# One 512-column product of the rounded weights with both halves of the activations, in two gated feed-forward layers

## The chip, the core and the metric

One core of a Trainium2 chip runs the whole program. The metric is the device time of one execution in microseconds (us). Three runs of the kernel before gave 1236.71, 1239.26 and 1241.05 us, so a median of 1239.26 us.

## What is computed

The program is a chain of two blocks over 256 tokens of 1024 features in float32: a first block (attention and a mixture of 32 experts) and a second one, whose first and last parts are gated feed-forward layers ("ffn 0" and "ffn 1"), with a mixer between them. The change touches only the feed-forward layers:

```python
def swiglu(x, w_in, w_out):
    gate, up = jnp.split(x @ w_in, 2, axis=-1)      # w_in: 1024 x 5632
    return (jax.nn.silu(gate) * up) @ w_out         # w_out: 2816 x 1024
```

## The kernel before, in words

**Products in two parts.** A float32 product is made from operands cut in two: `high`, rounded to the type fp32r, and `rest`, what the rounding left. Each product is three matmuls: high by high, high by rest, rest by high (`product`, L2217 to L2219). The activations of a layer lie transposed in `hTh` and `hTl` (high and rest; 8 slices of 128 features by 256 tokens).

**Units and halves.** The gate and up weights of a layer come as 11 units (j = 0 to 10). A unit is 256 columns of gate and the same 256 of up, and is taken as two halves (f = 0, 1) of 128 + 128 columns. ScalarE (ACT) rounds a half of the weights (`wh`, L1218), VectorE (DVE) subtracts (`wl`, L1778), TensorE (PE) consumes it. There are three split buffers, so the split of a half waits until PE is done with the half three before. The layout "keep" of these buffers lies 8 elements beyond the layout "stream".

**Gate and up.** The weights are stationary (128 x 128) and the activations move past them (256 tokens). For each kind (gate, up) and each f there are 8 slices k of the features, three matmuls each, and the result for f stands in columns 256 f to 256 f + 255 of one PSUM bank. Only the first unit of ffn 1 is made the other way, by tokens (`unit_by_tokens`): its result is multiplied, and then transposed by PE into a bank named `actT`, from which ACT and DVE cut it in two.

**Behind each unit.** ACT makes silu of the gate bank (L1253), DVE multiplies by the up bank (L1819), ACT rounds the product (`high`, L1261), DVE subtracts (`rest`, L1831). `step` sets the order on both engines: first half of unit j + 2, then the silu or product of unit j, then the high or rest of unit j - 1, then the second half of unit j + 2.

**Banks.** `plan_banks` fixes which of the eight PSUM banks each result uses and so who waits for whom: `open_bank` makes PE wait until the last user of the bank has emptied it. Gate and up of unit j use banks 2 (j % 2) and 2 (j % 2) + 1, and `actT` bank 4.

**The start of ffn 0.** After the last group of experts PE adds their results (L2619), then runs 16 matmuls of an identity without a use (`keep_busy`, L2166), then for each token tile and half the four transposes of the normed activations (`turn`, L2175), as soon as DVE has written them. Meanwhile ACT and DVE do two norms in a row (`two_norms`): squares on ACT (L1012), roots, products on DVE (L1891). ACT and DVE then cut the transposed activations in two (L1241, L1801). A transpose of 84 rows of small parameters (`cols`, L2698) stands inside the first half of the first unit, and ACT copies it (L1268) behind the silu of that unit.

## Time and profile before

| | |
|---|---|
| median of three runs | 1239.26 us |
| the profiled execution | 1235.68 us |
| its span | 1234.0 us |
| PE busy | 1063.0 us, 86% |
| DVE busy | 510.6 us, 41% |
| ACT busy | 405.2 us, 33% |
| data moved | 357.13 MB, 289 GB/s over the span |

In a line of groups stand the line of the code, engine and operation, output and inputs, shapes, the count, and the busy time with the mean of one; then the idle time before them with its releaser. A matmul's duration of 281 ns is the time from its start to its modelled end; since matmuls overlap, the pace is read from the distance of two starts. In the timeline a row begins with start and duration in us, and idle time before it stands in brackets. In a row of windows each engine has its busy time and count; PEclk is the granted TensorE clock, 1.00 for 2.4 GHz and 0.50 for 1.2 GHz.

### The profile page before, as it was taken

What the parts mean: (1) busy time and instruction counts of PE and PEld (TensorE: products, weight loads), DVE (VectorE), ACT (ScalarE), POOL (GpSimd) and SP (SyncE); (2) the same over time, 40 slices, a digit from 0 to 9 for tenths busy, and PEclk for the clock granted to TensorE, in tenths of its full rate; (3) what the DMA queues carried; (4) which work ended last, traced back from release to release, by engine and by line L of the source; (5) the groups of instructions that cost most, each with busy time, mean ns of one, the idle gap of its engine ahead of it and who ended that gap; (6) DMA issues with size and microseconds to landing.
All of it is one profiled execution on the core that took longest, in us unless ns stands there. A gap on an engine that the chain in (4) does not pass through costs nothing.

```text
span 1234.0 us, 16450 instructions
## 1 busy us (share of the span) xinstructions
PE 1063.0 (86%) x7210; PEld 806.4 (65%) x7210; DVE 510.6 (41%) x618; ACT 405.2 (33%) x492; POOL 44.6 (4%) x73
## 2 busy tenths in 40 slices
PE   7999999665857382738899999999999999999998
PEld 6885693221313130313489999889988878999986
DVE  4554641120202020202075555466754887554544
ACT  3436741000100000000064344355645535534432
POOL 2001200000000000000010000000000320000000
PEclk9999999888778787969999999999999999999999
DMA  9999899999999999999985555465544356555530
GB/s 356 297 406 372 311 367 385 429 428 428 428 428 426 429 427 428 427 424 420 400 298 191 167 199 204 153 208 212 180 162 169 128 182 222 165 177 205 187 120 35
DMA packets 112822, 357.13 MB, mean 289 GB/s; under 512 B 8406, under 2 KB 55146, under 8 KB 98156
## 3 DMA queue, kind: packets, MB, share of 16 engines
q1 hardware_dynamic: 111116, 352.59, 74.0%
q10 hardware_dynamic: 1632, 3.45, 0.8%
q8 instruction: 59, 0.97, 0.3%
q14 instruction: 15, 0.12, 0.0%
HBM read 354.97 MB, written 1.05 MB: 289 GB/s over the span
## 4 chain that ended last, share of the span: by engine, by line
PE 70%; DMA 22%; DVE 3%; ACT 2%; issue 1%; SPq 1%; POOL 0%; DVEq 0%; ACTq 0%
PE psum L2217 17%; PE psum L2219 17%; PE psum L2218 17%; DMA spare<-in_moe_w_gate_dram 5%; DMA ring<-in_moe_w_down_dram 5%; DMA spare<-in_moe_w_up_dram 5%; DMA spare<-in_moe_w_down_dram 5%; PE psum L2563 4%; PE psum L2611 3%; DMA ring<-in_moe_w_up_dram 2%; PE psum L2550 2%; DMA ring<-in_sb_w_in_dram 1%; PE psum L2500 1%; PE psum L2619 1%; PE psum L2273 1%
## 5 line engine op out<-in xcount | busy, mean ns | idle before, releaser
L2217 PE MATMUL psum<-hTh,wh_keep 128*128 128x256 f32 x800 | 225.3, 282 | 0.6 <-DVE hTl L1801 0.6
L2218 PE MATMUL psum<-hTl,wh_keep 128*128 128x256 f32 x800 | 224.8, 281 | 0.0
L2219 PE MATMUL psum<-hTh,wl_keep 128*128 128x256 f32 x800 | 224.7, 281 | 0.0
L1778 DVE TENSOR_TENSOR wl_stream<-ring,wh_stream 128x2048 fp32r<-128x2048 f32 x52 | 119.8, 2311 | 108.7 <-ACT wh_stream L1218 108.5
L1778 DVE TENSOR_TENSOR wl_keep<-ring,wh_keep 128x2048 fp32r<-128x2048 f32 x49 | 111.9, 2291 | 105.8 <-ACT wh_keep L1218 105.8
L2217 PEld LDWEIGHTS psum<-hTh,wh_keep 128*128 128x128 f32 x800 | 150.7, 188 | 0.9 <-issue 0.8
L2218 PEld LDWEIGHTS psum<-hTl,wh_keep 128*128 128x128 f32 x800 | 150.8, 188 | 0.0
L2219 PEld LDWEIGHTS psum<-hTh,wl_keep 128*128 128x128 f32 x800 | 150.7, 188 | 0.0
L1218 ACT ACTIVATE wh_stream<-ring 128x2048 fp32r<-128x2048 f32 x52 | 99.4, 1916 | 150.6 <-PE psum L2219 150.6
L2563 PE MATMUL psum<-spare,m_xT 128*32 128x512 f32 x416 | 90.1, 668 | 58.0 <-DMA ring<-in_moe_w_up_dram 32.6
L1218 ACT ACTIVATE wh_keep<-ring 128x2048 fp32r<-128x2048 f32 x49 | 93.6, 1919 | 124.5 <-PE psum L2219 124.0
L2563 PE MATMUL psum<-ring,m_xT 128*32 128x512 f32 x352 | 97.1, 660 | 13.8 <-DMA ring<-in_moe_w_up_dram 12.5
L2217 PE MATMUL psum<-wh_stream,hTh 128*128 128x512 f32 (+1 forms) x256 | 98.0, 383 | 0.8 <-DVE wl_stream L1778 0.8
L2219 PE MATMUL psum<-wh_stream,hTl 128*128 128x512 f32 (+1 forms) x256 | 96.4, 377 | 0.0
L2218 PE MATMUL psum<-wl_stream,hTh 128*128 128x512 f32 (+1 forms) x256 | 96.3, 376 | 0.0
L1734 DVE TENSOR_TENSOR m_h<-m_sg,psum 128x512 f32<-128x512 f32 x8 | 8.2, 1027 | 201.5 <-PE psum L2563 167.5
L2563 PEld LDWEIGHTS psum<-spare,m_xT 128*32 128x32 f32 x416 | 24.0, 122 | 98.9 <-issue 96.4
L2611 PE MATMUL psum<-ring,m_sg 128*32 128x512 f32 x288 | 55.1, 741 | 33.0 <-DMA spare<-in_moe_w_down_dram 17.1
L1170 ACT ACTIVATE m_xT<-psum,ccol 128x128 f32<-128x128 f32 x32 | 12.0, 456 | 178.4 <-PE psum L2506 178.4
L2217 PE MATMUL psum<-wh_stream,actTh 128*128 128x512 f32 x176 | 68.7, 390 | 0.0
L2218 PE MATMUL psum<-wl_stream,actTh 128*128 128x512 f32 x176 | 68.5, 389 | 0.0
L2219 PE MATMUL psum<-wh_stream,actTl 128*128 128x512 f32 x176 | 68.5, 389 | 0.0
(374 smaller groups left out, 1655.5 us busy)
## 6 DMA issues: line engine op xcount, KB each, us to landing
ring<-in_ffn_w_in_dram SPq DMA_DIRECT2D x44, 1024.0 KB, 7.7
ring<-in_moe_w_down_dram SPq DMA_DIRECT2D x18, 2048.0 KB, 37.5
ring<-in_w_mix_in_dram SPq DMA_DIRECT2D x32, 1024.0 KB, 6.7
spare<-in_moe_w_up_dram SPq DMA_DIRECT2D x14, 2048.0 KB, 35.1
ring<-in_ada_w_dram SPq DMA_DIRECT2D x24, 1024.0 KB, 15.2
ring<-in_moe_w_gate_dram SPq DMA_DIRECT2D x12, 2048.0 KB, 33.2
spare<-in_moe_w_gate_dram SPq DMA_DIRECT2D x12, 2048.0 KB, 37.7
ring<-in_moe_w_up_dram SPq DMA_DIRECT2D x10, 2048.0 KB, 36.6
```

Source lines behind the costliest of these rows:

```text
L1170: last = a.activation(m_xT[:, c, :], psum[:, 1, P * (c - 4):P * (c - 4) + P], ACT.Identity, scale=expert_cols[:, 0, c:c + 1], bias=expert_ ...
L1218: a.activation(dst, src, ACT.Copy).then_inc(split_h, 1)
L1778: v.tensor_tensor(split_half(h, wl), raw_half(h), split_half(h, wh).bitcast(FP32), ALU.subtract)\
L2217: t.matmul(dst, sh, mh, start=first, stop=False, skip_group_check=True)
L2218: t.matmul(dst, sh, ml, start=False, stop=False, skip_group_check=True)
L2219: return t.matmul(dst, sl, mh, start=False, stop=final, skip_group_check=True)
L2273: last = t.matmul(b[CAP * e:CAP * e + CAP, :], crep[:, 4 * s + i, :], w[:, i, NB * h:NB * h + NB], start=(s == 0 and i < 2), stop=(s == 1 ...
L2500: last = t.matmul(psum[:, c // 4, P * (c % 4):P * (c % 4) + P], hn[:, tt, P * c:P * c + P], m_sel[:, tt].rearrange("p e s -> p (e s)"), st ...
L2550: last = t.matmul(psum[CAP * e:CAP * e + CAP, 4 + i, :], m_xT[:, k, CAP * e:CAP * e + CAP], w[e // 2][e % 2][kk], start=(k == 0), stop=(k ...
L2563: last = t.matmul(psum[CAP * e:CAP * e + CAP, 4 + i, :], m_xT[:, k, CAP * e:CAP * e + CAP], w[e][:, k, :], start=(k == 0), stop=(k == KD - 1))
L2611: last = t.matmul(psum[CAP * e:CAP * e + CAP, 6 + half, :], m_hT[:, f, CAP * e:CAP * e + CAP], w[e][:, f, NB * half:NB * half + NB], start ...
L2619: t.matmul(psum[:, 2 * tt + half, :], m_wT[:, tt, :], m_y[:, NB * half:NB * half + NB], start=not final, stop=True, skip_group_check=final ...
```

## The change

The parts `hTh` and `hTl` of the activations are laid side by side in one area `hT_parts` (slice k: 256 columns high, 256 columns rest). In the gate/up units that have weights as stationary operand (11 in ffn 0, 10 in ffn 1), the two matmuls with the rounded weights become one of 512 columns: it fills a whole bank, whose left half gets high by high and whose right half gets high by rest. The matmul with the rest of the weights adds into the right half. Every (kind, f) now has its own bank, so a unit uses four, and two units use all eight.

The two halves of a bank have to be added. ACT copies the right halves of two banks in one instruction (gate into `sil`, up into `prod`); DVE adds the left halves of both banks to it, again one instruction for gate and one for up; ACT makes silu in SBUF; DVE multiplies in SBUF. The rounded weights of these units lie in the "stream" layout, the rest in the "keep" layout. `actT` moves to bank 2. The `cols` transpose moves ahead of the first `turn`, behind `keep_busy`, which now has 15 matmuls instead of 16, and goes to bank 7; its copy on ACT stands ahead of `two_norms`. Two semaphores of loads are merged into one.

```diff
@@ plan_banks
-                plan.use(("actT",), bank=4)
+                plan.use(("actT",), bank=2)
             else:
-                plan.use(("gate", n, j), bank=2 * (j % 2))
-                plan.use(("up", n, j), bank=2 * (j % 2) + 1)
+                for f in range(2):
+                    for i, kind in enumerate(("gate", "up")):
+                        plan.use((kind, n, j, f), bank=4 * (j % 2) + 2 * i + f)
...
+    plan.use(("cols",), bank=7)
     transposes(2)
-    plan.use(("cols",), bank=4)
@@ areas
-        hTh = area("hTh", TAIL + 4 * HALF, KD, T, dt=F32R)
-        hTl = area("hTl", TAIL + 5 * HALF, KD, T, dt=F32R)
+        hT_parts = area("hT_parts", TAIL + 4 * HALF, KD, 2, T, dt=F32R)
+        hTh, hTl = hT_parts[:, :, 0, :], hT_parts[:, :, 1, :]
...
-            if unit[0] == "in" and unit[1:] != (1, 0):
+            if unit[0] == "in" and unit[1:] != (1, 0) and part is wl:
                 return kept[b].rearrange("p (k w n) -> p k w n", k=KD, w=2)
@@ ACT, silu(j)
-                    b = await_full(act, ("gate", n, j))
                     if j >= 2:
                         act.wait_ge(prod_s, n * n_in + j - 1)
-                    emptied(a.activation(sil[:, j % 2, :], b, ACT.Silu), ("gate", n, j))
+                        act.wait_ge(rest_s, n * n_in + j - 1)
+                    for i, (kind, dst) in enumerate((("gate", sil), ("up", prod))):
+                        await_full(act, (kind, n, j, 1))
+                        a.activation(by_k(dst[:, j % 2, :], 2), both_banks(j, i)[:, :, T:2 * T], ACT.Copy)\
+                         .then_inc(corr_s, 1)
+                    await_copied(act, ("gate", n, j, 1))
+                    a.activation(sil[:, j % 2, :], sil[:, j % 2, :], ACT.Silu).then_inc(silu_s, 1)
@@ ACT, start of ffn 0
             split_first(0)
+            b = await_full(act, ("cols",))
+            emptied(a.activation(cols, b[:, 0:84], ACT.Copy), ("cols",))
             two_norms()
@@ DVE, product(j)
-                    b = await_full(dve, ("up", n, j))
...
-                    emptied(v.tensor_tensor(prod[:, j % 2, :], sil[:, j % 2, :], b, ALU.mult), ("up", n, j))
+                    copied = 2 * (n * (n_in - 1) + j)
+                    for i, (kind, dst) in enumerate((("gate", sil), ("up", prod))):
+                        dve.wait_ge(corr_s, copied + i + 1)
+                        part = by_k(dst[:, j % 2, :], 2)
+                        emptied(v.tensor_tensor(part, both_banks(j, i)[:, :, 0:T], part, ALU.add), (kind, n, j, 1))
...
+                    dve.wait_ge(silu_s, n * (n_in + 1) + j + 1)
+                    v.tensor_tensor(prod[:, j % 2, :], sil[:, j % 2, :], prod[:, j % 2, :], ALU.mult).then_inc(prod_s, 1)
@@ PE, start of ffn 0
-            keep_busy(psum[:, 7, :], 16)
+            keep_busy(psum[:, 7, :], 15)
+            pe.wait_ge(colrow_s, 48)
+            b = open_bank(pe, ("cols",))
+            filled(t.transpose(b[:, 0:84], rows84, ident[0:84, 0:84]), ("cols",))
@@ PE, ffn(n)
+                            b = open_bank(pe, (kind, n, j, f))
                             for k in range(KD):
-                                last = product(banks[i][:, T * f:T * f + T], (uh[:, k, i, :], ul[:, k, i, :]),
-                                               (hTh[:, k, :], hTl[:, k, :]), k == 0, k == KD - 1)
+                                t.matmul(b, uh[:, k, i, :], hT_parts[:, k].rearrange("p a n -> p (a n)"),
+                                         start=(k == 0), stop=False, skip_group_check=True)
+                                last = t.matmul(b[:, T:2 * T], ul[:, k, i, :], hTh[:, k, :],
+                                                start=False, stop=(k == KD - 1), skip_group_check=True)
+                            filled(last, (kind, n, j, f))
```

How the instructions stand now, at three places. First ACT at the start of ffn 0, before (L1228 rounds the first gate weights, L1012 are the squares of the norms, L1027 and L1029 their roots):

```order
L1228 ACTIVATE wh_keep_108<-ring 128x8x128 [waits first_gate_landed,moe_used]
L1012 ACTIVATE squares_of,ss<-psum 128x512 [waits x_times_gain] x2
L1012 ACTIVATE squares_of,ss<-x 128x1024 [waits ss_ready]
L1027 ACTIVATE rs<-ss,rs 128x1 [waits x_inverse_mean,act_steps]
L1029 ACTIVATE ss<-rs 128x1
L1012 ACTIVATE squares_of,ss<-psum 128x1024 [waits x_times_gain]
```

and the same place of the changed kernel (`small<-psum` is the copy of `cols`):

```order
L1235 ACTIVATE wh_stream_100<-ring 128x8x128 [waits first_gate_landed,moe_used]
L1299 ACTIVATE small<-psum 128x84 [waits bank7_full]
L1019 ACTIVATE squares_of,ss<-psum 128x512 [waits x_times_gain] x2
L1019 ACTIVATE squares_of,ss<-x 128x1024 [waits ss_ready]
L1034 ACTIVATE rs<-ss,rs 128x1 [waits x_inverse_mean,act_steps]
L1036 ACTIVATE ss<-rs 128x1
L1019 ACTIVATE squares_of,ss<-psum 128x1024 [waits x_times_gain]
```

The copy of `cols` has come in ahead of the squares, and it waits for PE.

Second, PE at the same time, of the changed kernel (L2633 adds the experts' results, L2180 is `keep_busy`, L2654 the transpose of `cols`, L2189 the first `turn`):

```order
L2633 MATMUL psum<-m_xT,m_wT 128x512 [waits moe_y_gated] x2
L2633 MATMUL psum<-m_xT,m_wT 128x512 x2
L2180 MATMUL psum<-ident 128x128 x15
L2654 MATMUL psum<-ident,rows_70 128x84 [waits bank7_free,colrows_landed]
L2180 MATMUL psum<-ident 128x128 [waits bank4_free]
L2180 MATMUL psum<-ident 128x128
L2189 MATMUL psum<-ident,hn 128x128 [waits hn_ready]
L2189 MATMUL psum<-ident,hn 128x128 x3
```

The transpose stands behind the 15 matmuls without a use.

Third, unit 2 of ffn 1 on PE. Before, at its first matmul (L2217 to L2219 are one product in three matmuls; buffer 109 is the last half of unit 1, buffer 110 the first of unit 2):

```order
L2218 MATMUL psum<-hTl,wh_keep_109 128x256
L2219 MATMUL psum<-hTh,wl_keep_112 128x256
L2217 MATMUL psum<-hTh,wh_keep_110 128x256 [waits split_rest,bank1_free,bank0_free]
L2218 MATMUL psum<-hTl,wh_keep_110 128x256
L2219 MATMUL psum<-hTh,wl_keep_113 128x256
```

Both banks of the unit were opened there, and `actT` was in neither. Of the changed kernel, inside the first half of the same unit, from the last matmul of gate to the second slice of up:

```order
L2710 MATMUL psum<-hT_parts,wl_keep_113 128x256
L2708 MATMUL psum<-hT_parts,wh_stream_102 128x512 [waits bank2_free]
L2710 MATMUL psum<-hT_parts,wl_keep_113 128x256
L2708 MATMUL psum<-hT_parts,wh_stream_102 128x512
L2710 MATMUL psum<-hT_parts,wl_keep_113 128x256
```

The first matmul of up now waits for bank 2, whose last user is `actT`. What empties it is the last of these on DVE (L1830 are the two sums of unit 1, L1835 its product, L1840 the rest of unit 0 out of `actT`):

```order
L1789 TENSOR_TENSOR wl_keep_112<-ring,wh_stream_101 128x2048 [waits split_high]
L1830 TENSOR_TENSOR sil<-psum,sil 128x512 [waits corrections_copied]
L1830 TENSOR_TENSOR prod<-psum,prod 128x512 [waits corrections_copied]
L1835 TENSOR_TENSOR prod<-sil,prod 128x512 [waits bank5_free,bank7_free,gate_silu]
L1840 TENSOR_TENSOR actTl<-psum,actTh 128x512 [waits act_high]
```

It stands behind the sums and the product of unit 1, as it stood behind the one product of unit 1 before.

## Rows read from the trace of the kernel before

**Rows 1.** Windows: busy us and count by engine, clock, DMA share, GB/s

```profile
655.00:675.00 20.00, 20.00 (x171) 20.00 (x170) 11.58 (x10) 7.12 (x8) 0.00 (x0) 1.00 0.52 162
1120.00:1160.00 40.00, 40.00 (x340) 40.00 (x339) 20.09 (x14) 17.45 (x15) 0.00 (x0) 1.00 0.52 188
1180.00:1200.00 20.00, 20.00 (x90) 16.57 (x89) 9.17 (x4) 6.79 (x4) 0.00 (x0) 1.00 0.40 151
```

**Rows 2.** Timeline (start us, us), PE, gate/up unit of ffn 1

```profile
1089.73 0.28 PE L2219 MATMUL psum<-hTh,wl_keep 128*128 128x256 f32 x1
...
1109.96 0.28 PE L2219 MATMUL psum<-hTh,wl_keep 128*128 128x256 f32 x1
```

**Rows 3.** Timeline, PE, down projection of ffn 1

```profile
1184.76 0.39 PE L2219 MATMUL psum<-wh_stream,actTl 128*128 128x512 f32 x1
...
1204.93 0.39 PE L2218 MATMUL psum<-wl_stream,actTh 128*128 128x512 f32 x1
```

**Rows 4.** Timeline, PE, first projections of the program

```profile
43.97 0.28 PE L2218 MATMUL psum<-ehTl,ewh 128*128 128x256 f32 x1
...
56.93 0.28 PE L2219 MATMUL psum<-ehTh,ewl 128*128 128x256 f32 x1
```

**Rows 5.** Timeline, PE, start of ffn 0

```profile
621.32 4.18 PE L2166 MATMUL psum<-ident 128*128 128x128 f32 x36
...
625.33 0.60 PE L2175 MATMUL psum<-ident,hn 128*128 128x128 f32 x4
...
626.74 0.66 PE L2175 MATMUL psum<-ident,hn 128*128 128x128 f32 x4
...
628.90 0.36 PE L2217 MATMUL psum<-hTh,wh_keep 128*128 128x256 f32 x1 [0.62 <-DVE hTl L1801]
...
631.82 0.24 PE L2698 MATMUL psum<-ident,rows 84*128 84x84 f32 x1
```

**Rows 6.** Timeline, ACT, start of ffn 0

```profile
619.76 0.60 ACT L1012 ACTIVATE squares_of<-psum 128x512 f32<-128x512 f32 x1 [0.90 <-DVE x L1868]
```

**Rows 7.** Timeline, DVE, start of ffn 0

```profile
625.93 1.41 DVE L1891 SCALAR_TENSOR_TENSOR hn<-x,rs,gain 128x512 f32<-128x512 f32 x2
627.27 2.68 DVE L1801 TENSOR_TENSOR hTl<-psum,hTh 128x512 fp32r<-128x512 f32 x4
```

**Rows 8.** Line L1268 (min/median/max ns)

```profile
L1268 ACT ACTIVATE small<-psum x1: 238/238/238, 643.0 to 643.0; 128x84 f32<-128x84 f32 x1
```

**Rows 9.** Timeline, ACT, end of unit 1 and end of unit 2 of ffn 1

```profile
1065.97 1.92 ACT L1218 ACTIVATE wh_keep<-ring 128x2048 fp32r<-128x2048 f32 x1 [4.26 <-PE psum L2219]
1067.80 0.58 ACT L1253 ACTIVATE sil<-psum 128x512 f32<-128x512 f32 x1
...
1077.33 1.92 ACT L1218 ACTIVATE wh_keep<-ring 128x2048 fp32r<-128x2048 f32 x1 [3.82 <-PE psum L2219]
```

**Rows 10.** Timeline, DVE, after unit 1 of ffn 1

```profile
1067.92 2.29 DVE L1778 TENSOR_TENSOR wl_keep<-ring,wh_keep 128x2048 fp32r<-128x2048 f32 x1 [3.89 <-ACT wh_keep L1218]
1070.13 0.68 DVE L1819 TENSOR_TENSOR prod<-sil,psum 128x512 f32<-128x512 f32 x1
1070.96 0.69 DVE L1826 TENSOR_TENSOR actTl<-psum,actTh 128x512 fp32r<-128x512 f32 x1
```

**Rows 11.** Groups of DVE by line: a product with both operands in SBUF

```profile
L2095 DVE TENSOR_TENSOR zu<-zu,zv 128x512 f32<-128x512 f32 x4 | 2.8, 689 | 3.4 <-ACT zv L1364 3.4
```

**Rows 12.** Windows in the stage of the experts

```profile
239.00:242.00 3.00, 3.00 (x16) 0.68 (x12) 0.00 (x0) 0.00 (x0) 0.00 (x0) 0.50 1.03 437
243.00:246.00 3.00, 3.00 (x32) 0.95 (x28) 0.00 (x0) 0.00 (x0) 0.00 (x0) 1.00 1.00 426
318.50:324.00 5.50, 5.48 (x28) 1.36 (x32) 0.00 (x0) 0.00 (x0) 0.00 (x0) 0.50 1.01 426
567.00:569.50 2.50, 0.00 (x0) 0.00 (x0) 1.21 (x3) 0.00 (x0) 0.00 (x0) 1.00 1.01 413
570.50:573.50 3.00, 3.00 (x16) 3.00 (x15) 0.17 (x1) 0.00 (x0) 0.00 (x0) 0.50 1.04 431
```

More of the change, by code:

```diff
@@ L417, in build_program @@
             "gain_sg_landed", "out_stored"))
-        gain_in = {i: sem(f"gain_landed{i}") for i in (4, 5, 7)}
+        gain_in = {i: sem(f"gain_landed{i}") for i in (4, 5)}
         gain_rows_in, gain_spread, gain_filled = sem("gain_rows_landed"), sem("gain_spread"), sem("gain_filled")
@@ L466, in build_program @@
         main, over = Experts("moe", 0), Experts("over", RING_A)
-        first_rows_used, tok_s = sem("first_rows_used"), sem("token_silu")
+        first_rows_used, silu_s = sem("first_rows_used"), sem("gate_silu")
+        corr_s = sem("corrections_copied")
         over_done, first_gate_in = sem("over_done"), sem("first_gate_landed")
@@ L487, in bank, with both_banks @@
             return psum[:, uses[name][0], :]
+        def both_banks(j, i):
+            return psum[:, 4 * (j % 2) + 2 * i:4 * (j % 2) + 2 * i + 2, :]
         def open_bank(pe, name):
@@ L588, in build_program @@
                 bank_name = None
-                if unit[0] == "in" and i == 1:
-                    bank_name = ("tok", 1) if unit[1:] == (1, 0) else ("up", unit[1], unit[2])
+                if unit[0] == "in" and unit[1:] != (1, 0):
+                    bank_name = ("up", unit[1], unit[2], i)
+                elif unit[0] == "in" and i == 1:
+                    bank_name = ("tok", 1)
                 elif unit[0] == "down" and unit[2] == n_out - 1:
@@ L1265, in beside @@
                 def beside(j):
-                    if n == j == 0:
-                        b = await_full(act, ("cols",))
-                        emptied(a.activation(cols, b[:, 0:84], ACT.Copy), ("cols",))
-                    elif n == 0 and j == 1:
+                    if n == 0 and j == 1:
                         act.wait_ge(if_s, 48)
@@ L1402, in _ @@
             act.wait_ge(gg_s, NT)
-            act.dma_start(gain1, row(final2_g)).then_inc(gain_in[7], 16)
+            act.dma_start(gain1, row(final2_g)).then_inc(gain_in[5], 16)
             step(mix0 + 16)
@@ L1814, in product @@
                         return
-                    await_copied(dve, ("gate", n, j))
-                    b = await_full(dve, ("up", n, j))
-                    if j >= 2:
-                        dve.wait_ge(rest_s, n * n_in + j - 1)
-                    emptied(v.tensor_tensor(prod[:, j % 2, :], sil[:, j % 2, :], b, ALU.mult), ("up", n, j))
-                    await_copied(dve, ("up", n, j))
-                    dve.sem_inc(prod_s, 1)
+                    copied = 2 * (n * (n_in - 1) + j)
[3 more added lines that the diff above has]
+                        emptied(v.tensor_tensor(part, both_banks(j, i)[:, :, 0:T], part, ALU.add), (kind, n, j, 1))
+                    for kind in ("gate", "up"):
+                        await_copied(dve, (kind, n, j, 1))
+                        dve.sem_inc(bank_free[uses[kind, n, j, 0][0]], 1)
+                    dve.wait_ge(silu_s, n * (n_in + 1) + j + 1)
+                    v.tensor_tensor(prod[:, j % 2, :], sil[:, j % 2, :], prod[:, j % 2, :], ALU.mult).then_inc(prod_s, 1)
                 def rest(j):
@@ L2151, in _ @@
             ffn(1)
-            dve.wait_ge(gain_in[7], 16)
+            dve.wait_ge(gain_in[5], 32)
             for tt in range(NT):
@@ L2679, in ffn @@
                         continue
-                    banks = [open_bank(pe, (kind, n, j)) for kind in ("gate", "up")]
                     for f in range(2):
@@ L2687, in ffn @@
                                 pe.wait_ge(split_l, 1)
+                            b = open_bank(pe, (kind, n, j, f))
                             for k in range(KD):
-                                if j == f == i == 0 and k % 4 == 0:
+                                if n == j == f == i == 0 and k % 4 == 0:
                                     await_hT(2, k // 4)
-                                last = product(banks[i][:, T * f:T * f + T], (uh[:, k, i, :], ul[:, k, i, :]),
-                                               (hTh[:, k, :], hTl[:, k, :]), k == 0, k == KD - 1)
-                            if f == 1:
-                                filled(last, (kind, n, j))
-                            if n == j == f == i == 0:
-                                pe.wait_ge(colrow_s, 48)
-                                b = open_bank(pe, ("cols",))
-                                filled(t.transpose(b[:, 0:84], rows84, ident[0:84, 0:84]), ("cols",))
+                                t.matmul(b, uh[:, k, i, :], hT_parts[:, k].rearrange("p a n -> p (a n)"),
[3 more added lines that the diff above has]
+                            filled(last, (kind, n, j, f))
                         half_done(h, last)
@@ L2735, in ffn @@
                             half_done(h, last)
-            keep_busy(open_bank(pe, ("gate", 0, 0)), 1)
+            keep_busy(open_bank(pe, ("gate", 0, 0, 0)), 1)
             def turns_of_second_tile(i, tt, k):
```

4 lines of the change are left out of this document (2 added, 2 removed).

## The prediction

> **What bounds the kernel now.** I read the busy slices first, then windows of the two feed-forward layers, then the timelines around their starts. In the gate/up units PE is busy all the time at the full clock, while DVE and ACT are at about half and the DMA share is 0.52 [rows 1]. The reader should see there that nothing but PE sets the pace, so a shorter stream of matmuls is won in full, and every microsecond that PE has to wait is lost in full. The same holds for the down projection (third row of [rows 1]). What can make PE wait is read from the places where it waits for one result: the start of ffn 0, where its first product is released by DVE's last cut of the transposed activations [rows 5, 7], and the first units of ffn 1, where banks change their use [rows 9, 10].
>
> **The stream of matmuls.** The pace is the distance of starts. 172 matmuls of 256 columns stand between 1089.73 and 1109.96 us: 20.23 / 171 = 118.3 ns each [rows 2]. 90 of 512 columns stand between 1184.76 and 1204.93 us: 20.17 / 89 = 226.6 ns [rows 3]. Per slice k, PE now issues three of 256 columns, 354.9 ns, and will issue one of 512 and one of 256, 344.9 ns. That is 10.0 ns for each slice. There are 21 units (11 + 10) x 2 halves x 2 kinds x 8 slices = 672 of them: **-6.7 us**. The streamed columns are the same 768, so what goes is only the fixed part of one instruction (118.3 - 106.7 = 11.6 ns at 2.4 GHz), and 512 columns cost 1.7 ns more of it. The stationary operand now comes from the layout without the shift of 8 elements, and the trace has 256-column products with unshifted weights only in the first projections: 110 between 43.97 and 56.93 us, 118.9 ns [rows 4], 0.6 ns more. Over 1344 matmuls that would be at most 0.8 us back. I take 0, since the moved-past operand of [rows 3] is unshifted as well, and keep -5.9 as the upper end. At the lower end the fixed part might go without the 1.7 ns: -7.8 us.
>
> The Trainium skill (TensorE: Matmul & The Clock Gate, section "Back-to-back issue gap") gives an isolated warm gap of N / 2.4 + 2.5 ns, so that a matmul saved would be worth 2.5 ns and the sum here 1.7 us. The rows disagree, 11.6 ns of fixed part at 256 columns [rows 2], and the measurement decides.
>
> **The sums behind each unit.** ACT gets two copies of 128 x 512 out of PSUM, each like its silu, 0.58 us [rows 9]; DVE gets two sums of a PSUM and an SBUF operand, 0.68 us like its product [rows 10], and its product has both operands in SBUF now, 0.69 us [rows 11]. That is 1.2 us on ACT and 1.4 us on DVE per unit, where a unit takes PE 1077.33 - 1065.97 = 11.36 us [rows 9] and DVE is busy 11.58 of 20 us at most [rows 1]. PE's work hides it: a bank of unit j is wanted again by unit j + 2, which starts a whole unit after j has ended, and the sums are done some 5.7 us after the end (worked out below). The cut of the second half of unit j + 2 is delayed on both engines by about half a microsecond, but PE wants it some 16 us after the end of unit j and it is there after about 10. The loads wait for the cuts, and the DMA engines have half their time free. I cost all this at **0**; without the cover it would be 2.6 us x 21, but nothing in the trace takes the cover away in the steady units.
>
> **The start of ffn 0.** Here cover is missing. The copy of `cols` stands ahead of the squares on ACT and needs PE's transpose, which stands behind 15 matmuls without a use. In the trace the 16 and the two of the first `turn` are 36 records from 621.32 to 625.33 us [rows 5], 0.223 us for each matmul, so 15 end at about 621.32 + 3.34 = 624.66. The transpose takes 0.24 us [rows 5] and the copy 0.24 [rows 8]: the squares can start at about 625.15. Before, they started at 619.76, as soon as DVE had written the first product [rows 6]. Behind them hangs all that starts ffn 0: roots, DVE's `hn` (625.93 for the second tile), its transposes at 626.74, DVE's cuts at 627.27, PE's first product at 628.90, released by DVE [rows 5, 7]. That chain had no slack on it, since PE's first product waits 0.62 us for DVE and the transposes of the second tile follow `hn` at once. It moves as a whole: **+5.4 us**. What stands behind ACT's wait are also the first cuts of the weights, and they move with it. Bounds: +5.0 if a link is shortened because its other operand is already there, +5.8 if the transpose finishes later. The transpose that leaves the first unit gives back 0.05 to 0.2 us (631.82, [rows 5]), which I leave out.
>
> **The clock behind that wait.** `keep_busy` now ends some 4.2 us before the first `hn`, and until the first product PE has only the four transposes with gaps between. At 567.00 to 569.50 us nothing stood on PE and the clock was still 1.00, and in the dense stretch right behind, 570.50 to 573.50, it was 0.50, that is 1.2 GHz [rows 12]. So a gap of that size is enough to lose it. At 0.50 PE issued 16 matmuls in 3 us, at 1.00 it issued 32 [rows 12], so half of each low stretch is lost. The low stretches that lie under dense work last from about 3.0 us (570.50 to 573.50 and 239 to 242) to 5.5 us (318.50 to 324.00) [rows 12]. Half of 3 to 5.5 is 1.5 to 2.7: I take **+2.0 us**, and 0 as the other end, since the stretch is not empty.
>
> **The bank of `actT`.** In ffn 1 `actT` now shares bank 2 with the first half of up in unit 2. PE comes there after 8 slices of gate, 8 x 0.345 = 2.8 us after the start of the unit. Unit 1 ends at 1065.9: that releases ACT's next cut at 1065.97 [rows 9]. On DVE follow its cut of the same half (1067.92 to about 1070.13), then two sums at 0.70 each in place of the product (to 1071.5), the product (with 0.12 for its waits, to 1072.3), and only then the rest out of `actT`, 0.1 + 0.69, which frees the bank at 1073.1 [rows 10, 11]. ACT does not delay that: its silu waits for DVE's first sum at 1070.8 and the rounding of `actT` is done at about 1072.0. Before, this rest ended at 1071.65, and nobody waited for it. PE wants the bank at 1065.9 + 2.8 = 1068.7: **+4.5 us**, bounds 4.0 (ACT's and DVE's steps overlap better) and 5.0. The empty stretch is longer than the one at 567, so here too the clock may fall, at the same price of 2.0 us. I leave it out of the sum: work before and behind it is dense, and it is a case of its own below.
>
> Elsewhere banks 4 to 7 were used by unit 9 before the down projection takes them, a whole unit earlier, and the transposes behind ffn 0 take banks of unit 10 late in the down projection; both at 0.
>
> **The sum.** -6.7 + 5.4 + 2.0 + 4.5 = +5.2 us. The profiled execution, 1235.68 us with a span of 1234.0, would become 1240.9 with a span of 1239.2. Its time is 3.6 us under the median of the runs shown, so against that median I forecast 1239.26 + 5.2 = 1244.5 us.
>
> **Rivals.**
> - *The clock holds at the start of ffn 0.* For it: four transposes lie in the gap. Against it: the row at 570.50. Then 1244.5 - 2.0 = 1242.5 us, +3.2.
> - *It falls in both gaps.* For it: the second one is empty and 4.5 us long. 1246.5 us, +7.2.
> - *Only one of the two waits is real*, because PE's transpose of `cols` is early or the rest of `actT` comes ahead. Then -6.7 + 4.5 = -2.2, or -6.7 + 5.4 + 2.0 = +0.7; 1237 to 1240 us. Against both stands the order of the instructions.
> - *Faster: the shorter stream decides.* If both waits fall under other work, the 10.0 ns x 672 remain: 1232.6 us. It would need ACT to have done its squares before the copy, and DVE to free bank 2 before 1068.7, 4.4 us sooner than its own rows allow. It decides once the two waits together cost less than 6.7 us.
> - *The wide matmul wins next to nothing.* If the fixed part is not per instruction but hangs on the change of weights or the columns, 0 to 1.7 us of the 6.7 come, and the waits stay: 1249.5 to 1251.2 us. Against it: [rows 2, 3] have one change of weights per matmul in both, and still 512 columns cost 10.0 ns less than two times 256. The Trainium skill's rule above is at this end.
>
> **How the numbers follow.** The forecast has 0.50 (own range +3.8 to +6.8: 1243.1 to 1246.1), both gaps cold 0.12, the clock held 0.16, one wait only 0.09, faster 0.08, the wide matmul worth nothing 0.05. A measurement of this kernel tells a change from none above about 0.3%, 3.7 us. Slower by more: 0.50 + 0.12 + 0.03 of the held clock + 0.05 = 0.70. Within: 0.13 + 0.09 = 0.22. Faster by more: 0.08. The range leaves out the faster case, the worthless matmul and half of the one-wait case, 0.18 in all, and reaches from +0.2 to +8.7: 1239.5 to 1248.0 us.
>
> **What would show it.** In the profile after: slices in the gate/up units at 345 ns for the pair; ACT's squares starting about 5.4 us later after the experts' last result, idle before the copy of `cols` and released by PE; PE idle with the transposes, a granted clock of 0.50 at the first products of ffn 0; one idle of about 4.5 us on the wide matmul in ffn 1, released by DVE's rest out of `actT`; DVE about 30 us busier, ACT about 25. The prediction is wrong if the squares start as before, if the wait for bank 2 is under 1 us, or if the pair takes over 352 ns.

## The result and the profile after

The changed kernel takes 1242.92 us (median of 15 runs, 1241.22 to 1247.84), the kernel before 1236.94 us in the same comparison (15 runs, 1234.94 to 1241.05). The ratio is 1.0044 with a 95% interval of 1.0034 to 1.0054: 6.0 us slower by the medians. The profiled execution took 1243.55 us with a span of 1241.8. Two runs that lie far above the others of their kernel, 1266.18 us in E1 and 2705.11 us in E4, are not in the ratios below.

The page of the changed kernel: the engines, then two groups by line (busy time, mean ns of one, then the idle time before them and its releaser).

```profile
PE 1061.9 (86%) x6536; PEld 776.0 (62%) x6536; DVE 536.9 (43%) x660; ACT 426.5 (34%) x534; POOL 44.8 (4%) x73
...
L2708 PE MATMUL psum<-hT_parts,wh_stream 128*128 128x512 f32 x672 | 235.0, 396 | 4.6 <-DVE actTl L1840 4.3
L2710 PE MATMUL psum<-hT_parts,wl_keep 128*128 128x256 f32 x672 | 187.4, 279 | 0.0
```

672 matmuls of the gate/up units are gone (the page has 674 records fewer, one of them a matmul of `keep_busy`), DVE is 26 us busier and ACT 21. The wide matmul has 4.6 us of idle time before it, 4.3 of them ended by DVE's rest out of `actT`.

The stream in a steady stretch, in the windows of the changed kernel (columns as in [rows 1]):

```profile
1100.00:1140.00 40.00, 40.00 (x232) 35.01 (x231) 26.43 (x24) 21.83 (x24) 0.00 (x0) 1.00 0.63 203
```

PE is still busy all the time, with 232 matmuls where [rows 1] has 340. By the starts of two wide matmuls 87 slices apart, 679.65 and 709.80 us, a slice takes 30.15 / 87 = 346.6 ns, against three times 118.3 [rows 2].

The start of ffn 0, timeline of PE, answering to [rows 5]:

```profile
621.79 3.40 PE L2180 MATMUL psum<-ident 128*128 128x128 f32 x29
625.03 0.24 PE L2654 MATMUL psum<-ident,rows 84*128 84x84 f32 x1
...
629.60 0.66 PE L2189 MATMUL psum<-ident,hn 128*128 128x128 f32 x4 [3.85 <-DVE hn L1905]
...
634.84 0.47 PE L2708 MATMUL psum<-hT_parts,wh_stream 128*128 128x512 f32 x1 [0.30 <-DVE hT_parts L1812]
```

and of ACT, answering to [rows 6, 8]:

```profile
625.30 0.24 ACT L1299 ACTIVATE small<-psum 128x84 f32<-128x84 f32 x1 [5.11 <-PE psum L2654]
625.44 0.59 ACT L1019 ACTIVATE squares_of<-psum 128x512 f32<-128x512 f32 x1
```

ACT stands idle for 5.11 us until PE has transposed `cols`; PE then stands idle for 3.85 us until DVE has written `hn`. The squares start at 625.44 us, 7.30 after the experts' last sum; before they started at 619.76, 1.98 after it. So they are 5.3 us late.

The bank of `actT`, first DVE (answering to [rows 10]), then PE:

```profile
1072.10 2.29 DVE L1789 TENSOR_TENSOR wl_keep<-ring,wh_stream 128x2048 fp32r<-128x2048 f32 x1 [3.77 <-ACT wh_stream L1225]
1074.31 0.68 DVE L1830 TENSOR_TENSOR sil<-psum,sil 128x512 f32<-128x512 f32 x1
1074.91 0.68 DVE L1830 TENSOR_TENSOR prod<-psum,prod 128x512 f32<-128x512 f32 x1
1075.74 0.69 DVE L1835 TENSOR_TENSOR prod<-sil,prod 128x512 f32<-128x512 f32 x1
1076.34 0.68 DVE L1840 TENSOR_TENSOR actTl<-psum,actTh 128x512 fp32r<-128x512 f32 x1
```

```profile
1077.08 0.50 PE L2708 MATMUL psum<-hT_parts,wh_stream 128*128 128x512 f32 x1 [4.25 <-DVE actTl L1840]
```

The rest out of `actT` ends at 1077.02, and 0.06 us later PE's first matmul of up in unit 2 starts, after 4.25 us of idle time.

The clock, in windows of the changed kernel, answering to [rows 12]:

```profile
626.00:629.50 3.50, 0.00 (x0) 0.00 (x0) 2.47 (x7) 3.40 (x11) 1.23 (x1) 1.00 1.09 347
630.50:633.50 3.00, 2.44 (x12) 2.14 (x11) 2.33 (x5) 1.64 (x6) 0.00 (x0) 0.50 0.25 89
634.50:640.00 5.50, 5.20 (x30) 4.55 (x30) 4.81 (x5) 5.01 (x4) 0.00 (x0) 1.00 0.29 98
883.50:886.00 2.50, 2.50 (x7) 1.91 (x7) 2.50 (x5) 0.58 (x2) 0.00 (x0) 0.50 1.03 392
1073.00:1077.00 4.00, 0.00 (x0) 0.00 (x0) 3.85 (x5) 1.15 (x3) 0.00 (x0) 1.00 0.71 234
1078.00:1081.00 3.00, 3.00 (x11) 2.61 (x10) 0.00 (x0) 0.00 (x0) 0.00 (x0) 0.50 0.00 0
```

It falls to 1.2 GHz after both gaps. After the first it is back at 2.4 GHz before the first product of ffn 0; after the second the low stretch lies under dense work. A third fall, at 883 us in the mixer, has no gap ahead of it.

Where the 7.9 us between the two profiled spans are (7.8 by the rounded spans), from the starts of the same instructions in both timelines (durations in us):

| stretch | before | after | |
|---|---|---|---|
| start to the experts' last sum | 617.78 | 618.14 | +0.4 |
| to the first product of ffn 0 | 11.12 | 16.70 | +5.6 |
| gate/up units of ffn 0 | 125.16 | 122.11 | -3.0 |
| down, mixer, to the transpose into `actT` | 305.53 | 306.93 | +1.4 |
| rest of the gate/up units of ffn 1 | 108.36 | 111.95 | +3.6 |
| down of ffn 1 and the end | 66.00 | 66.00 | 0.0 |

### The profile page after: what moved, and what is told of

Same layout as the page of the kernel before. It is cut to its first block, busy times and chain, and to the rows that moved or that the text cites. A ratio compares the mean times of both kernels' runs of the same rounds, so it can differ in the third digit from the quotient of the medians.

```text
span 1241.8 us, 15208 instructions
## 1 busy us (share of the span) xinstructions
PE 1061.9 (86%) x6536; PEld 776.0 (62%) x6536; DVE 536.9 (43%) x660; ACT 426.5 (34%) x534; POOL 44.8 (4%) x73
## 4 chain that ended last, share of the span: by engine, by line
PE 72%; DMA 19%; DVE 4%; ACT 3%; issue 1%; SPq 1%; POOL 0%; DVEq 0%; ACTq 0%; POOLq 0%
PE psum L2708 12%; PE psum L2231 11%; PE psum L2233 10%; PE psum L2232 10%; DMA spare<-in_moe_w_down_dram 7%; PE psum L2710 6%; DMA ring<-in_moe_w_down_dram 5%; PE psum L2577 4%; PE psum L2625 4%; DMA ring<-in_moe_w_up_dram 2%; DMA ring<-in_moe_w_gate_dram 2%; DMA spare<-in_moe_w_up_dram 2%; PE psum L2564 2%; PE psum L2514 2%; PE psum L2633 1%
## 5 line engine op out<-in xcount | busy, mean ns | idle before, releaser
L1225 ACT ACTIVATE wh_stream<-ring 128x2048 fp32r<-128x2048 f32 x93 | 177.5, 1913 | 205.4 <-PE psum L2233 125.4
L2708 PE MATMUL psum<-hT_parts,wh_stream 128*128 128x512 f32 x672 | 235.0, 396 | 4.6 <-DVE actTl L1840 4.3
L2710 PE MATMUL psum<-hT_parts,wl_keep 128*128 128x256 f32 x672 | 187.4, 279 | 0.0
L2708 PEld LDWEIGHTS psum<-hT_parts,wh_stream 128*128 128x128 f32 x672 | 126.8, 189 | 34.1 <-DVE actTl L1840 4.6
L1789 DVE TENSOR_TENSOR wl_keep<-ring,wh_stream 128x2048 fp32r<-128x2048 f32 x41 | 93.7, 2292 | 78.6 <-ACT wh_stream L1225 78.6
L2710 PEld LDWEIGHTS psum<-hT_parts,wl_keep 128*128 128x128 f32 x672 | 127.0, 189 | 0.0
L2231 PE MATMUL psum<-wh_stream,hT_parts 128*128 128x512 f32 (+1 forms) x256 | 98.6, 385 | 0.8 <-DVE wl_stream L1789 0.8
L2233 PE MATMUL psum<-wh_stream,hT_parts 128*128 128x512 f32 (+1 forms) x256 | 97.1, 379 | 0.0
L2232 PE MATMUL psum<-wl_stream,hT_parts 128*128 128x512 f32 (+1 forms) x256 | 96.9, 378 | 0.0
L1751 DVE TENSOR_TENSOR m_xT<-psum,g2b 128x512 f32<-128x512 f32 x16 | 10.3, 686 | 137.3 <-PE psum L2625 111.3
L2231 PEld LDWEIGHTS psum<-wh_stream,hT_parts 128*128 128x128 f32 x256 | 48.6, 190 | 10.3 <-DVE wl_stream L1789 1.7
```

The lines of the kernel that those rows point to most:

```text
L1225: a.activation(dst, src, ACT.Copy).then_inc(split_h, 1)
L1789: v.tensor_tensor(split_half(h, wl), raw_half(h), split_half(h, wh).bitcast(FP32), ALU.subtract)\
L2231: t.matmul(dst, sh, mh, start=first, stop=False, skip_group_check=True)
L2232: t.matmul(dst, sh, ml, start=False, stop=False, skip_group_check=True)
L2233: return t.matmul(dst, sl, mh, start=False, stop=final, skip_group_check=True)
L2708: t.matmul(b, uh[:, k, i, :], hT_parts[:, k].rearrange("p a n -> p (a n)"), start=(k == 0), stop=False, skip_group_check=True)
```

## The experiments

Theory: the stream of matmuls is shorter and the two waits of the prediction cost more than that. Rivals: the sums or the use of eight banks cost something; the wide matmul gains nothing; the clock alone. Each kernel is compared with the kernel before on the same chip.

**E1: the copy of `cols` behind the norms.**

```diff
             split_first(0)
-            b = await_full(act, ("cols",))
-            emptied(a.activation(cols, b[:, 0:84], ACT.Copy), ("cols",))
             two_norms()
+            b = await_full(act, ("cols",))
+            emptied(a.activation(cols, b[:, 0:84], ACT.Copy), ("cols",))
```

> The changed kernel, with ACT's copy of cols behind the two norms instead of ahead of them; nothing else. Theory (the chain of the norms waits 5.4 us for PE's transpose): the squares start as soon as DVE has written the first product, as before the change, the first wide product comes 5.4 us earlier, no gap of 3.85 us on PE, clock 1.00 there; 5.98 - 5.4 leaves about +0.6 us against the kernel before, 1237.5. Rival (something else in ffn 0 sets its start, for instance the cuts of the weights): PE waits for another engine in the same place and the time stays near +6 us, 1243. Second rival (the fall of the clock is only moved): +2, 1239.

Measured: 1239.87 us, ratio 1.0013 (1.0000 to 1.0025). The first product comes 11.13 us after the experts' last sum, as in the kernel before (11.12), and ACT waits for DVE again:

```profile
623.35 0.60 ACT L1019 ACTIVATE squares_of<-psum 128x512 f32<-128x512 f32 x1 [1.19 <-DVE x L1882]
```

The whole 5.6 us of that stretch are gone. By the ratios it is 0.31% less than the changed kernel, 3.8 us, less than the stretch gave back and nearer to the second rival than to the theory's 1237.5. The two intervals together leave room for 1.9 to 5.8 us, so the time does not contradict the stretch, but does not confirm its size either.

**E2: `actT` in bank 3.**

```diff
-                plan.use(("actT",), bank=2)
+                plan.use(("actT",), bank=3)
```

> The changed kernel, with actT in bank 3 instead of bank 2; bank 3 is wanted by the second half of up in unit 2, 8.3 us after the start of that unit, and DVE empties it about 7.1 us after. Theory (PE stands still 4.25 us for bank 2 and pays 1.7 us for the clock behind it): no wait of PE there, clock 1.00, 6.0 us less than the changed kernel: 1237.0, about level with the kernel before. Rival (the wait only moves, since bank 3 is late too): PE waits for DVE's rest at the second half of up, 1 to 4 us, 1239 to 1242. Rival on the clock (the dense work behind would be slow in any case): only 4.25 us less, 1238.7.

Measured: 1237.65 us, ratio 0.9997 (0.9982 to 1.0012). In the profile PE waits for no bank in ffn 1, and the rest of its gate/up units takes 105.84 us instead of 111.95: 6.1 us from one number; by the ratios the whole kernel is 0.47% faster, 5.8 us. The clock does not fall there.

**E3: both.** The edits of E1 and E2 together:

```diff
-                plan.use(("actT",), bank=2)
+                plan.use(("actT",), bank=3)
...
             split_first(0)
-            b = await_full(act, ("cols",))
-            emptied(a.activation(cols, b[:, 0:84], ACT.Copy), ("cols",))
             two_norms()
+            b = await_full(act, ("cols",))
+            emptied(a.activation(cols, b[:, 0:84], ACT.Copy), ("cols",))
```

> The changed kernel with both edits: copy of cols behind the norms, actT in bank 3. Theory (the two waits and the clock behind the second are all that was lost): the shorter stream alone is left, 672 slices at 8.4 ns (the pace read after the change, 346.6 ns a slice) = 5.6 us less than the kernel before: 1231.3. Rival (the sums on ACT and DVE or the use of all eight banks cost something too): between 1232.5 and 1236. Rival (the wide matmul gains nothing and the rest of the difference came from the waits): 1237.

Measured: 1230.53 us, ratio 0.9942 (0.9923 to 0.9961), 6.6 us under the kernel before by the medians. This version is the fastest of all. From ffn 0 on its longest wait of PE is 1.04 us, at the start of ffn 0, for `hn`. Windows of ffn 1:

```profile
1068.00:1075.00 7.00, 7.00 (x42) 6.13 (x41) 3.98 (x4) 3.70 (x4) 0.00 (x0) 1.00 0.20 48
1100.00:1140.00 40.00, 40.00 (x233) 35.02 (x232) 26.49 (x24) 20.50 (x21) 0.00 (x0) 1.00 0.54 182
```

The gate/up units take 122.11 and 105.84 us, so both waits, and the low clock behind the second, are gone and the shorter stream is left. In this one execution the first product comes 12.12 us after the experts' last sum, not 11.12 as in E1. One small instruction of DVE in the norm is behind it:

```profile
620.60 1.19 DVE L1892 SCALAR_TENSOR_TENSOR rs<-ss 128x1 f32<-128x1 f32 x1 [0.75 <-ACT squares_of L1019]
```

It takes 0.16 us in E1, 1.28 in E10 and 0.33 in E12, which is the kernel of E3 once more and has its first product after 11.26 us. So it goes with the execution; its cause is not known.

**E4: the `cols` part alone, in the kernel before.** The transpose goes behind 15 matmuls without a use, into bank 7, and the copy ahead of the norms; both leave the first unit (these lines are not shown):

```diff
-            keep_busy(psum[:, 7, :], 16)
+            keep_busy(psum[:, 7, :], 15)
+            pe.wait_ge(colrow_s, 48)
+            b = open_bank(pe, ("cols",))
+            filled(t.transpose(b[:, 0:84], rows84, ident[0:84, 0:84]), ("cols",))
...
             split_first(0)
+            b = await_full(act, ("cols",))
+            emptied(a.activation(cols, b[:, 0:84], ACT.Copy), ("cols",))
             two_norms()
```

> The kernel before, with the cols part of the change alone: transpose behind 15 matmuls without a use, into bank 7, its copy ahead of the norms. Theory: +5.4 us at the start of ffn 0, 1242.3, and a gap of about 3.9 us on PE ahead of the first turn. If the clock falls in that gap and is back before the first product, nothing is added; if not, up to 2 us more. Rival (the wait exists only with the new layout or the wide products): no change, 1237.

Measured: 1242.83 us, ratio 1.0036 (1.0021 to 1.0050). The stretch to the first product is 16.70 us, as in the changed kernel. The gap and the clock, PE's timeline and a window:

```profile
630.65 1.12 PE L2174 MATMUL psum<-ident,hn 128*128 128x128 f32 x4 [3.85 <-DVE hn L1890]
```

```profile
630.00:636.00 6.00, 5.35 (x25) 5.19 (x25) 4.76 (x11) 4.04 (x10) 1.12 (x1) 0.50 0.21 75
637.00:642.00 5.00, 5.00 (x45) 5.00 (x44) 4.09 (x4) 3.87 (x3) 0.00 (x0) 1.00 0.28 99
```

So the wait has nothing to do with the wide products. Here the clock stayed low for 6.8 us instead of 3.4, and yet the stretch to the first product is as long, and the gate/up units of ffn 0 take 125.33 us instead of 125.16. What a low clock costs ahead of the first product, E7 shows.

**E5: E3 with the wide matmul taken apart.**

```diff
-                                t.matmul(b, uh[:, k, i, :], hT_parts[:, k].rearrange("p a n -> p (a n)"),
-                                         start=(k == 0), stop=False, skip_group_check=True)
+                                t.matmul(b[:, 0:T], uh[:, k, i, :], hTh[:, k, :],
+                                         start=(k == 0), stop=(k == KD - 1), skip_group_check=True)
+                                t.matmul(b[:, T:2 * T], uh[:, k, i, :], hTl[:, k, :],
+                                         start=False, stop=False, skip_group_check=True)
```

> The kernel of e3_both with the wide product taken apart again: high by high into the left half of the bank and high by rest into the right half, two matmuls of 256 columns each; banks, copies, sums and layouts as in e3_both. Theory (the gain is the fixed part of 672 matmuls): the slice goes from 346.6 back to about 355 ns, 5.6 us more than e3_both (which was 6.6 us under the kernel before by medians), so 1236 or about level with the kernel before, 0 to -1 us. Rival (the gain of e3_both comes from the eight banks or from sums outside PE): stays at 1231. If the time is above the kernel before, the sums cost something.

Measured: 1238.12 us, ratio 1.0002 (0.9989 to 1.0015). A slice takes 355.1 ns (170 distances between 679.77 and 699.89 us), and the gate/up stretches are 125.03 and 108.36 us, those of the kernel before. The gain of E3 needs the wide matmul, and eight banks, two copies and two sums per unit cost nothing that can be seen. (Its profiled execution has the low clock under the experts' last sum, and so 12.84 us from there to the first product; that is outside the gate/up stretches.)

**E6: the wait kept, PE kept busy in it.**

```diff
                         for i, kind in enumerate(("gate", "up")):
...
+                            if (n, j, f, i) == (1, 2, 0, 1):
+                                keep_busy(open_bank(pe, ("up", 1, 2, 1)), 18)
                             b = open_bank(pe, (kind, n, j, f))
```

> The changed kernel as it is, with 18 matmuls of an identity without a use (into the bank that the second half of up takes later) while PE waits for bank 2. Theory (the wait is one loss, 4.25 us, and the fall of the clock behind it another, 1.7 us): PE's next wide product starts at the same distance from the end of unit 1, but the clock stays 1.00 behind it, 1.7 us less than the changed kernel: +4.3 against the kernel before, 1241.4. Rival (the clock falls only in some executions, or falls in any case): +6, 1243. Rival (the idle matmuls themselves delay up): over +6.

Measured: 1241.76 us, ratio 1.0028 (1.0018 to 1.0037). The timeline of PE and the window around it:

```profile
1080.34 4.18 PE L2180 MATMUL psum<-ident 128*128 128x128 f32 x36
1084.76 0.50 PE L2710 MATMUL psum<-hT_parts,wh_stream 128*128 128x512 f32 x1 [0.24 <-DVE actTl L1840]
```

```profile
1080.00:1090.00 10.00, 9.76 (x70) 8.88 (x69) 4.76 (x6) 3.74 (x5) 0.00 (x0) 1.00 0.38 120
```

The bank comes no sooner, the clock stays at 2.4 GHz, and the stretch is 110.36 us instead of 111.95: 1.6 us of the loss was the clock. The profiled execution is the slowest of the twelve, 1249.65 us; its excess over the changed kernel's profile lies ahead of the units of ffn 0 (5.9 us up to the experts' last sum, 1.8 from there to the first product), and the stretch read here is not touched by it.

**E7: the transpose ahead of the matmuls without a use.**

```diff
-            keep_busy(psum[:, 7, :], 15)
             pe.wait_ge(colrow_s, 48)
             b = open_bank(pe, ("cols",))
             filled(t.transpose(b[:, 0:84], rows84, ident[0:84, 0:84]), ("cols",))
+            keep_busy(open_bank(pe, ("T", 2, 1, 0)), 15)
```

> The changed kernel with the transpose of cols ahead of the 15 matmuls without a use instead of behind them; ACT's copy stays ahead of the norms. Theory (ACT waits for PE's transpose, and the 15 matmuls are most of that wait): the copy comes about 3.3 us earlier, the squares start some 2.1 us later than in the kernel before instead of 5.5, and PE's gap ahead of the first turn nearly closes: 3.3 us less than the changed kernel, 1239.6, +2.7 against the kernel before. Rival (the squares are late for another reason than the place of the transpose): no change, +6.

Measured: 1238.72 us, ratio 1.0007 (0.9995 to 1.0019). The stretch to the first product is 12.89 us: 1.8 over the kernel before, 3.8 under the changed one. ACT:

```profile
623.11 0.24 ACT L1299 ACTIVATE small<-psum 128x84 f32<-128x84 f32 x1 [2.27 <-PE psum L2653]
```

ACT's idle time falls from 5.11 to 2.27 us. The late squares follow the place of the transpose.

E7 also prices the low clock in that place. From the squares on, the changed kernel and E7 run the same chain, and DVE's `hn` come at the same distances (3.36, 4.02, 5.98 and 6.65 us in the one, 3.35, 4.02, 5.98 and 6.65 in the other). But E7 has no low clock there, and its first product comes 8.95 us after the squares, that of the changed kernel 9.40. The difference is in the transposes of the second token tile, first E7, then the changed kernel:

```profile
630.03 0.66 PE L2189 MATMUL psum<-ident,hn 128*128 128x128 f32 x4 [1.08 <-DVE hn L1905]
```

```profile
632.23 1.12 PE L2189 MATMUL psum<-ident,hn 128*128 128x128 f32 x4 [0.56 <-DVE hn L1905]
```

E2, E4 and E6, which lose the clock there too, take 9.41 us. So the low clock costs 0.46 us in that place, whether its stretch is 3.4 us long or 6.8.

**E8, E9, E10: the layouts.** Why a slice gains 8.3 ns and not 10.0, and what of it is the layout. Each is E3 with another choice of the shifted ("keep") and unshifted ("stream") buffers; E8 takes the shifted layout for both, as the kernel before, E9 the unshifted one for both, E10 exchanges them (and moves the third shifted buffer of the rounded weights by 1984 elements, to where it is free):

```diff
-            if unit[0] == "in" and unit[1:] != (1, 0) and part is wl:
+            if unit[0] == "in" and unit[1:] != (1, 0):
```

```diff
-            if unit[0] == "in" and unit[1:] != (1, 0) and part is wl:
-                return kept[b].rearrange("p (k w n) -> p k w n", k=KD, w=2)
```

```diff
-            if unit[0] == "in" and unit[1:] != (1, 0) and part is wl:
+            if unit[0] == "in" and unit[1:] != (1, 0) and part is wh:
...
-        keep_at = [(h + SKEW, l + SKEW) for h, l in stream_at[:2]] + [(HOLE + SKEW + 2 * HALF, HOLE + SKEW + 3 * HALF)]
+        keep_at = [(h + SKEW, l + SKEW) for h, l in stream_at[:2]] + [(HOLE + SKEW + NEXT, HOLE + SKEW + 3 * HALF)]
```

> The kernel of e3_both with the rounded weights of the gate/up units in the shifted layout (8 elements further), as in the kernel before; the rest as it is. Theory A (the stationary operand without the shift costs some tenths of a ns a matmul, as the first projections hinted, which is part of the 1.6 ns by which a slice is slower than forecast): the pace of a slice falls from 346.6 to 345 to 346 ns, 0.4 to 1.0 us less than e3_both. Theory B (the shift plays no part or the other way round: rounded weights in the unshifted layout suit the wide product): 346.6 or more, e3_both's time or up to 2 us above. The pace in the trace decides, the time hardly can.

> The kernel of e3_both with both the rounded weights and their rest of the gate/up units in the unshifted layout. So far a slice takes 346.7 ns with rounded weights unshifted and rest shifted, and 353.4 ns with both shifted (e8). Theory A (what counts is that the stationary operand of the wide product is unshifted like the activations that stream past it): 346.7 ns or less, e3_both's time, 1230 to 1231. Theory B (what counts is that the two stationary operands differ in their shift, since one is loaded while the other's product streams): about 353 ns, 4.5 us above e3_both, 1235.

> The kernel of e3_both with the shifts exchanged: rounded weights shifted, their rest unshifted (and the third shifted buffer of the rounded weights 1984 elements lower, where it is free). Theory A (the wide product's own stationary operand must be unshifted): about 353 ns a slice, 1235. Theory B (the two must differ): 346.7 ns, 1230 to 1231. If only one of the two matmuls changes its pace, the trace tells which: the distance behind the wide one is 231.7 now and was 234.8 with both shifted, the distance behind the narrow one 115.0 and 118.5.

Windows of the same stretch, of E8, E9 and E10:

```profile
1100.00:1140.00 40.00, 40.00 (x228) 34.76 (x228) 24.77 (x22) 21.20 (x23) 0.00 (x0) 1.00 0.63 210
```

```profile
1100.00:1140.00 40.00, 40.00 (x228) 34.67 (x227) 25.20 (x22) 21.64 (x24) 0.00 (x0) 1.00 0.63 210
```

```profile
1100.00:1140.00 40.00, 40.00 (x230) 34.88 (x229) 26.39 (x24) 20.57 (x22) 0.00 (x0) 1.00 0.56 189
```

| | rounded weights | their rest | ns a slice | gate/up of ffn 0, us | time, ratio to before |
|---|---|---|---|---|---|
| before, narrow | shifted | shifted | 354.9 | 125.16 | |
| E5, narrow | unshifted | shifted | 355.1 | 125.03 | 1.0002 (0.9989 to 1.0015) |
| E8, wide | shifted | shifted | 353.3 | 124.44 | 0.9980 (0.9966 to 0.9994) |
| E9, wide | unshifted | unshifted | 353.3 | 124.44 | 0.9973 (0.9961 to 0.9986) |
| E10, wide | shifted | unshifted | 351.0 | 123.68 | 0.9972 (0.9960 to 0.9983) |
| E3, wide | unshifted | shifted | 346.6 | 122.11 | 0.9942 (0.9923 to 0.9961) |

My theory A for E8, that shifted rounded weights might be faster, fell: they are 6.7 ns a slice slower. Of the two theories behind E9 and E10 neither holds alone. Equal shifts give 353.3 ns, shifted or unshifted, where theory A had E9 as fast as E3; different shifts are faster, as theory B has it, but not equally so. In the narrow form E5 shows nothing of it. By the mean distances of starts in ffn 0, the wide matmul and the narrow one behind it take 231.7 and 115.0 ns in E3, 234.7 and 118.6 in E8, 236.0 and 117.3 in E9, 233.5 and 117.5 in E10, where streams of one width have 226.6 and 118.3 [rows 3, 2]. It is not the work of ACT and DVE beside it: in E3 the wide matmul takes 231.4 to 231.8 ns and in E9 236.0 to 236.1, whether they are busy or idle. The times alone cannot tell E8, E9 and E10 apart, only these three from E3.

**E11, E12: E1 and E3 once more, one profile each.** For the fall of the clock in the mixer.

> The kernel of e1 once more, for one profile. In the profiles so far the clock fell for 3.4 us in the mixer, behind the narrow matmuls at 880 us, in all four kernels that have actT in bank 2 together with the wide matmul, and in none of the seven others, although up to that place e1 and e3 have the same instructions. Theory (chance: the place is close to losing the clock, and an execution loses it or not): e1 shows no fall this time, or e3 shows one. Rival (something goes with the kernel): again a fall in e1 and none in e3; then down0 to actT is 306.9 us here and 305.4 there.

> The kernel of e3 once more, for one profile, beside e11. By chance a fall of the clock at about 880 us in one of the two or in neither; by the rival none here and one in e11. In both cases the first product of ffn 0 some 11 to 12 us after the experts' last sum, the gate/up units of ffn 0 in 122.1 us, and no wait for the bank of actT: 1229 to 1232 us.

Measured, one execution each: 1238.28 and 1232.72 us. The clock fell at 877 to 881 us in E11 and at 878 to 882 in E12, where E3 had shown nothing; the stretch from the down projection of ffn 0 to the transpose into `actT` is 306.95 and 307.01 us, 306.98 in E1 and 305.33 in E3. So two executions of one kernel, E3 and E12, differ in it: before the fall stand eight narrow matmuls of 4 rows (1.99 us) and small transposes, and the place loses the clock or keeps it. It costs 1.5 us where it comes, in either kernel. That the kernel has no part in it is not shown: all five profiles of a kernel with the wide matmul and `actT` in bank 2 have the fall (the changed kernel, E1, E6, E7, E11), and of the nine others only E12. Why that should be, with the same instructions up to that place in E1 and E3, stays open.

## Why the prediction was right

**The stream of matmuls: the term was mis-sized, and its reason is not borne out.** I forecast 10.0 ns a slice and -6.7 us; it is 8.3 ns and about -5.6 us (-3.0 of it in ffn 0). I put the gain down to the fixed part of one instruction, by paces from two different kinds of product [rows 2, 3]. E8 shows what the wide matmul alone brings with the layouts of the kernel before: 1.6 ns a slice, 1.1 us in all. The other 6.7 ns come only with the rounded weights unshifted and their rest shifted (E3 against E8 and E9; the exchange in E10 gives 2.3 of them), and the unshifted weights I had priced at 0 to +0.8 us against the change. Where the layouts are equal, the saving is in the range of the rival of the worthless wide matmul, which had 0.05; the term came near the forecast only because the change happens to use the fastest of the layouts, and that too is luck. The step that failed is to take the paces of two streams of one width each for a stream that alternates between them. No run tells whether the fixed part is smaller than 11.6 ns, or is saved in full and lost again to the alternation. The Trainium skill (TensorE: Matmul & The Clock Gate, section "Back-to-back issue gap") gives 2.5 ns a matmul for the isolated warm gap; that is close to the 1.6 ns of E8 and E9, and far from the 8.3 ns of the kernel as it stands.

**The sums: right at 0.** E5 has them without the gain, and is level with the kernel before.

**The start of ffn 0: right.** +5.4 forecast for the squares, 5.3 measured. The first product is 5.6 us late in the profile after and in E4, which has that part alone, 0 in E1, 1.8 in E7.

**The clock behind that wait: the step failed in its place.** I forecast that the clock falls there, which it did, and that its low stretch reaches under the dense products, +2.0 us. In the profile after it was back before the first product; with E4's low stretch of 6.8 us the products lost 0.2 us. What it slows there are the transposes. Those of the first tile fit into the time that PE waits for `hn`, those of the second do not, and with them the first product comes 0.46 us later (E7 against the changed kernel). So the term is 0.5 us, a quarter of the forecast, and it is already in the 5.6 us of the stretch, where the chain behind the squares is 0.2 us shorter otherwise (8.95 us in E7, 9.14 in the kernel before).

**The bank of `actT`: right on the wait, and the clock belonged here.** +4.5 forecast, 4.25 measured, and the fall behind it, which I had left out of the sum as a case of 0.12, came, here and in E1, E7 and E11, every profile that has the wait and nothing in it: E6 prices it at 1.6 us, E2 wait and clock together at 6.1. So it was not the case of the forecast but the one of both gaps cold that came true, and the time fell into the forecast's own range because the errors on the clock, 1.5 too much in one place and 1.6 too little in the other, cancel. That part of the hit is luck.

**The sum.** Forecast +5.2 us, measured +6.0 by the medians, ratio 1.0044. By the terms as the runs have them: -5.6 + 5.6 + 4.25 + 1.6 = +5.9. The profile's 7.9 us hold in addition 0.4 us of the stage before and the fall in the mixer, 1.4. If that fall belongs to the changed kernel, as its five profiles leave possible, the terms give +7.3, above the measured +6.0 (interval of the ratio: +4.2 to +6.7).

## What to carry to other kernels

When banks or buffers are dealt out anew, list for every one its last reader before and after, and for each the place of that reader in its engine's queue: here one number in the plan, bank 2 or 3, was worth 6 us, and a copy placed ahead of a chain of norms another 5.6, as much as the whole gain. Work that keeps an engine busy in a gap becomes a wait as soon as a result that others need is queued behind it. And when operands move, try their address offsets one by one: by its pace, a wider matmul won 1.1 us with equal offsets, 2.6 and 5.6 with the two different ones.

## What the runs showed that I had not expected

In the stream that alternates between 512 and 256 columns, the pace of TensorE depends on the shifts of the two stationary operands: 353.3 ns a slice with equal shifts, 351.0 and 346.6 with the two unequal ones, and no effect in the narrow form (354.9 with equal, 355.1 with unequal shifts). A shift is 8 elements of 4 bytes. What in the loading of weights or in the streaming makes this was not tried, nor any other shift; E8 to E10 show only that both operands count and that the two unequal cases are not alike.

The low stretches of the clock after the two gaps were 3.4 us in most places and 6.8 behind the first gap in E2 and E4. What one costs goes by what lies under it: 0.5 us under transposes that mostly wait for DVE, 1.6 under dense products.
